# Hybrid attention and DeltaNet block on 8 cores: x and modulation tiles loaded alternately, gates computed in columns, row products of the own query merged

### What is the reference?

```python
c_act = silu(c)
mod = c_act @ w_ada + b_ada                      # 2048 -> 3 * 2048
shift, scale, gate = split(mod, 3)
h = rmsnorm(x, norm_g) * (1 + scale) + shift
p = h @ w_in                                     # q, k, v, z of both branches, f, a, b
# A: forgetting attention, per head
F = cumsum(log_sigmoid(f + b_f))
o = softmax(rms(q) @ rms(k).T * scale + F_i - F_j, causal) @ v
# B: gated DeltaNet, per head, chunks
q, k, v = split(silu(causal_depthwise_conv(qkv)))     # 4 taps
q, k = l2norm(q) * scale, l2norm(k)
g, beta = -exp(A_log) * softplus(a + dt_bias), sigmoid(bt)
gc = cumsum(g in the chunk)
# triangular solve of (I + strict(beta k k.T * decay)), then the scan over chunks
mixed = concat(attention * silu(fz), rmsnorm(delta) * silu(gz))
x = x + gate * (mixed @ w_out)
out = rmsnorm(x, final_g)
```

### What was edited?

The loads of x are issued one by one between those of the modulation tiles, VectorE handles both alternately, and the last part of h is done in two halves. The three row products of the own query become two: one with 264 columns whose moving operand takes h_hi and h_lo together (both now lie in one tensor), and one of 132 columns that adds to the second half; ScalarE and VectorE then add the halves. The gates are turned first and computed with frames on partitions; the cumulative sums are products with a triangular matrix of ones. The delta steps of head 0 are spread otherwise. In the last period the loads and splits of w_out follow tables, the gate and final_g rows are loaded in slots of their own, and GpSimd's products with final_g go to VectorE.

```diff
-        BEGIN_LOADS = (1, 5, 13, 21)
+        BEGIN_LOADS = (5, 9, 20, 26)
...
-            return {16: (0, 1, 2, 3), 18: (17, 4, 5, 6), 19: range(7, 15), 25: (15,), 26: (18, 19), 27: (20, 21),
-                    28: (22, 23)}.get(slot, (slot - 5,) if slot > 28 else ())
+            return {12: (0, 1, 2, 3), 13: (17, 4, 5, 6), 14: range(7, 15), 23: (15,), 28: (18,), 29: (19,), 30: (20,),
+                    31: (21,), 32: (22, 23), 33: (24,), 34: (25, 26), 35: (27,), 36: (28, 29), 37: (30,),
+                    38: (31, 32), 39: (33,), 40: (34, 35)}.get(slot, (slot - 5,) if slot > 40 else ())
...
+        WO_FIRST_LOADS = (19, 21, 23, 25, 27, 28, 29, 30)
+        WO_FIRST_SPLITS = (23, 25, 26, 27, 28, 30, 31, 32)
...
-        GATES_ROWS = 2 + 7 + 4 + NB
-        GATES_SLOT = 14
+        GATES_DVE, GATES_ACT = 2 + 6 + 2 + 5, 5
+        GATES_TURN, GATES_SUM, GATES_STORE = 0, 5, 7
...
-            for tb in range(NB):
+            def load_x(tb):
                 sp.dma_start(x_rows[:, tb, :], x_all[tb]).then_inc(rows_loaded[tb], 16)
+
+            load_x(0)
             for n in range(2 * KT):
-                if n == 4:
-                    sp.wait_ge(x_squared, NB)
+                if n + 1 < NB:
+                    load_x(n + 1)
...
-                for n, (w, h) in enumerate(((hi, h_hi), (hi, h_lo), (lo, h_hi))):
-                    pe.matmul(to[:, 0:P + HALO], w[:, 0:P], h[:, kt, OWN0 - HALO:SEQ], start=(kt == 0 and n == 0),
-                              stop=(kt == KT - 1 and n == 2))
+                own_q = lo_hi[:, :, kt * SEQ + OWN0 - HALO:(kt + 1) * SEQ]
+                pe.matmul(to[:, 0:2 * (P + HALO)], hi[:, 0:P], own_q, start=(kt == 0), stop=False)
+                pe.matmul(to[:, P + HALO:2 * (P + HALO)], lo[:, 0:P], h_hi[:, kt, OWN0 - HALO:SEQ], start=False,
+                          stop=(kt == KT - 1))
...
+                    if m == 0 and slot == GATES_TURN:
                         pe.wait_ge(consts, CONSTS)
-                        pe.wait_ge(gates_dve, GATES_ROWS)
+                        pe.wait_ge(gates_act, 1)
                         for j in range(NB):
-                            mm = pe.transpose(blk(mAB, j)[:, 0:96], blk(g_u[0:96, :], j), ident[0:96, 0:96])
+                            mm = pe.transpose(gate_in[:, j * GATES:(j + 1) * GATES], blk(g_u[0:GATES, :], j),
+                                              ident[0:GATES, 0:GATES])
+                        mm.then_inc(gates_turned, 1)
+                    if m == 0 and slot == GATES_SUM:
+                        pe.wait_ge(dve_consts, 8)
+                        pe.wait_ge(gates_dve, 2 + 6 + 2)
+                        pe.matmul(mD[:, 0:H * NB], upto[:, :], gate_log[:, :, 32:32 + H], start=True, stop=True)
+                        for j in range(NB):
+                            mm = pe.matmul(blk(mAB, j)[0:32 + H, :], gate_log[:, j, 0:32 + H], upto[:, :],
+                                           start=True, stop=True)
                         mm.then_inc(gates_turned, 1)
...
-            for kt in range(KT):
-                mod_tile(2 * kt)
-                if kt == KT - 1:
-                    split_h(kt - 1)
-                mod_tile(2 * kt + 1)
-                mod_cols(kt)
-                if 0 < kt < KT - 1:
-                    split_h(kt - 1)
+            for n in range(2 * KT):
+                if n < NB:
+                    if n == 0:
+                        scale_x(0)
+                    if n + 1 < NB:
+                        scale_x(n + 1)
+                    take_x(n)
+                mod_tile(n)
+                if n % 2 == 1:
+                    mod_cols(n // 2)
+                if NB < n < 2 * KT - 2 and n % 3 != 2:
+                    split_h((n - NB - 1) // 3 * 2 + n % 3)
+            split_h(KT - 2)
...
+                    dve.wait_ge(q_raw_lo, m + 1)
+                    dve.tensor_tensor(q_raw[:, :], to[:, P + HALO:2 * (P + HALO)], q_raw[:, :], ALU.add)\
+                        .then_inc(q_raw_sum, 1)
...
+                if ch < 2:
+                    dve.wait_ge(y_added, 2 * ch + 2)
+                    dve.tensor_tensor(half(y_scaled, ch), yc, half(fg_all[:, :], ch), ALU.mult).then_inc(y_gained, 1)
...
-            for ch in range(0, CHUNKS, 2):
-                dve.wait_ge(y_gained, ch + 1)
-                dve.tensor_scalar(half(y_scaled, ch), half(y_scaled, ch), yrstd, None, ALU.mult).then_inc(y_done_dve, 1)
+            for ch in range(2, CHUNKS):
+                dve.scalar_tensor_tensor(out=half(y_scaled, ch), in0=half(y[:, :], ch), scalar=yrstd,
+                                         in1=half(fg_all[:, :], ch), op0=ALU.mult, op1=ALU.mult).then_inc(y_done_dve, 1)
```

More of the change, by code:

```diff
@@ L112, in hybrid_block @@
         begin.close()
-        x_junk, c_row = ada[:, 4, :], ada[0:1, 5, :]
+        x_junk, c_row = xT[:, :, SEQ - P:SEQ], ada[0:1, 5, :]
         main = ExitStack()
[L116 to L121, removed]
+        H_END, W_END = KT * SEQ, KT * SEQ + W_RING * HALF
+        lo_hi = sb("lo_hi", [P, 2, W_END + OWN_RING * HALF], F32R, main)
+        h_lo, h_hi = (lo_hi[:, i, 0:H_END].rearrange("p (k s) -> p k s", k=KT) for i in range(2))
+        wr_lo, wr_hi = (lo_hi[:, i, H_END:W_END].rearrange("p (a b c) -> p a b c", a=W_RING, b=4) for i in range(2))
+        own_lo, own_hi = (lo_hi[:, i, W_END:].rearrange("p (a b) -> p a b", a=OWN_RING) for i in range(2))
         key_or_t = [sb("key_or_t0", [P, SEQ], F32, main), sb("key_or_t1", [P, SEQ], F32, main)]
@@ L486, in chain_loads @@
             def chain_loads(m, slot):
-                if m == 0 and slot == 15:
-                    sp.wait_ge(gates_dve, GATES_ROWS)
+                if m == 0 and slot == GATES_STORE:
+                    sp.wait_ge(gates_dve, GATES_DVE)
+                    sp.wait_ge(gates_act, GATES_ACT)
                     sp.dma_start(rows_dram[1], g_u[0:H, :]).then_inc(rows_stored, 16)
@@ L604, in _ @@
                         pool.memset(g_u[:, :], 0.0).then_inc(u_zero, 1)
-                    if m == H - 1 and 0 <= slot - 30 < 2 * KT and wo_lo_place(slot - 30)[0] is wo_lo_pool:
-                        split_wo(slot - 30)
+                    if m == H - 1:
+                        for q in wo_splits(slot):
+                            if wo_lo_place(q)[0] is wo_lo_pool:
+                                split_wo(q)
                     if slot == 31:
@@ L611, in _ @@
                         pool.tensor_tensor(b, b, causal_fox[:, :], ALU.add).then_inc(fox_masked, 1)
[L614 to L618, removed]
         @block.tensor
@@ L944, in _ @@
                     act.wait_ge(h_affine, NB * (kt + 1))
+                    act.activation(h_hi[:, kt, :], xT[:, kt, :], ACT.Copy).then_inc(h_hi_done, 1)
                 else:
-                    act.wait_ge(h_last, 1)
-                act.activation(h_hi[:, kt, :], xT[:, kt, :], ACT.Copy).then_inc(h_hi_done, 1)
+                    for g in range(2):
+                        act.wait_ge(h_last, g + 1)
+                        act.activation(half(h_hi[:, kt, :], g), half(xT[:, kt, :], g), ACT.Copy).then_inc(h_hi_done, 1)
                 if kt in BEGIN_SPLITS:
@@ L969, in silu_conv, with gates_first @@
                 act.activation(t, t, ACT.Silu).then_inc(conv_silu, 1)
-            def gates_rows():
-                rows = slice(0, 96)
+            def gates_first():
+                rows = slice(0, GATES)
                 act.wait_ge(begin_used, BEGIN - 1)
@@ L1106, in _ @@
                         log_exp_tables()
+                    if m == 0 and slot == GATES_SUM:
+                        beta_cols()
+                        decay_rows()
                     if m < H - 1:
@@ L1124, in _ @@
                     if m == H - 1:
-                        if slot == 30:
+                        for q in wo_splits(slot):
+                            split_wo(q)
+                        if slot == 29:
                             act.wait_ge(own_used, KT * m + 12)
@@ L1145, in _ @@
             act.wait_ge(y_norm, 2)
-            for ch in range(1, CHUNKS, 2):
+            for ch in range(2):
                 act.wait_ge(y_gained, ch + 1)
@@ L1201, in split_h @@
                     .then_inc(h_lo_done, 1)
[L1203 to L1207, removed]
[L1208 to L1217 removed]
+            dve.wait_ge(silu_c, 2)
+            dve.wait_ge(dve_consts, 10)
+            for n in range(2 * KT):
[11 more added lines that the diff above has]
+            split_h(KT - 2)
             last = KT - 1
@@ L1222, in _ @@
             dve.wait_ge(x_out_dve, NB)
-            xb = blocks(xT[:, last, :])
-            dve.scalar_tensor_tensor(out=xb, in0=xb, scalar=a_col[:, last:KT], in1=spread(s_valid[:, last, :], NB),
-                                     op0=ALU.mult, op1=ALU.add).then_inc(h_last, 1)
-            split_h(last)
+            for g in range(2):
+                xb = blocks(half(xT[:, last, :], g), 4)
+                dve.scalar_tensor_tensor(out=xb, in0=xb, scalar=a_col[:, last:KT],
```

(75 more changed lines are left out.)

132 lines of the change are left out of this document (76 added, 56 removed).

### Where does the old version spend its time?

The page is one execution under the profiler, slowest core; times in us unless marked ns, Lnnn a source line. Parts: engine busy times, 40 slices in busy tenths (PEclk is TensorE's granted clock), DMA queues, the critical chain, the costliest instruction groups (busy, mean ns, idle before and its releaser), DMA issues.

```text
span 1267.6 us, 16285 instructions; the slowest of 8 cores (1255.7 to 1267.6 us)
## 1 busy us (share of the span) xinstructions
PE 1142.0 (90%) x5952; PEld 952.0 (75%) x5952; DVE 772.1 (61%) x1968; ACT 504.1 (40%) x887; POOL 409.6 (32%) x320
## 2 busy tenths in 40 slices
PE   5376678599999999999999999999999999999795
PEld 3354457487888788888888888888888888887673
DVE  3898976944854486448644771378136813681676
ACT  6666553132523242324333432343233323332654
POOL 1212222421345134512441254115511451144334
PEclk9798889789999999999999999999999999999898
DMA  8989804333155314531453133113411341139474
GB/s 270 317 272 300 293 9 125 95 99 92 43 149 142 99 43 114 169 101 42 112 163 116 43 103 106 49 43 100 109 44 40 98 118 36 48 92 241 139 256 137
DMA packets 61041, 157.48 MB, mean 124 GB/s; under 512 B 7305, under 2 KB 7305, under 8 KB 55457
## 3 DMA queue, kind: packets, MB, share of 16 engines
q1 hardware_dynamic: 60962, 156.44, 40.9%
HBM read 155.30 MB, written 1.12 MB: 123 GB/s over the span
## 4 chain that ended last, share of the span: by engine, by line
PE 74%; DVE 14%; DMA 5%; ACT 4%; issue 2%; POOL 0%; SPq 0%; ACTq 0%; DVEq 0%; POOLq 0%
PE ps L654 49%; PE ps L702 5%; DVE ada L1187 4%; PE ps L699 2%; DMA ada<-in_w_mod 2%; PE ps L850 2%; PE ps L756 2%; PE ps L742 2%; DMA own_raw<-in_w_own 2%; PE ps L828 1%; DVE small L1377 1%; PE ps L816 1%; PE ps L752 1%; ACT ada L900 1%; PE ps L771 1%
## 5 line engine op out<-in xcount | busy, mean ns | idle before, releaser
L654 PE MATMUL ps<-h_hi,wr_hi 128*128 128x512 f32 x1008 | 341.0, 420 | 41.1 <-DVE h_lo L1200 30.2
L569 POOL TENSOR_TENSOR wr_lo<-w_raw,wr_hi 128x512 fp32r<-128x512 f32 x120 | 160.8, 1340 | 509.5 <-ACT wr_hi L916 509.5
L654 PE MATMUL ps<-h_lo,wr_hi 128*128 128x512 f32 x1008 | 317.8, 397 | 0.0
L654 PE MATMUL ps<-h_hi,wr_lo 128*128 128x512 f32 x1008 | 314.3, 393 | 0.0
L654 PEld LDWEIGHTS ps<-h_hi,wr_hi 128*128 128x128 f32 x1008 | 175.4, 192 | 75.8 <-issue 51.6
L574 POOL TENSOR_TENSOR own_lo<-own_raw,own_hi 128x512 fp32r<-128x512 f32 x128 | 166.9, 1316 | 182.4 <-ACT own_hi L924 181.9
L654 PEld LDWEIGHTS ps<-h_hi,wr_lo 128*128 128x128 f32 x1008 | 191.5, 190 | 44.1
L654 PEld LDWEIGHTS ps<-h_lo,wr_hi 128*128 128x128 f32 x1008 | 191.8, 190 | 42.7
L924 ACT ACTIVATE own_hi<-own_raw 128x512 fp32r<-128x512 f32 x128 | 80.2, 630 | 197.1 <-DMA own_raw<-in_w_own 194.2
L1021 ACT ACTIVATE small<-ps 128x128 f32<-128x128 f32 x64 | 17.7, 277 | 250.9 <-PE ps L771 250.9
L916 ACT ACTIVATE wr_hi<-w_raw 128x512 fp32r<-128x512 f32 x120 | 74.9, 625 | 70.4 <-DMA w_raw<-in_w_main 70.3
(11 more groups left out here) (242 smaller groups left out, 1858.6 us busy)
## 6 DMA issues: line engine op xcount, KB each, us to landing
ada<-in_w_mod SPq DMA_DIRECT2D x32, 1024.0 KB, 14.7
own_raw<-in_w_own SPq DMA_DIRECT2D x128, 256.0 KB, 4.0
w_raw<-in_w_main SPq DMA_DIRECT2D x126, 256.0 KB, 2.7
mixed<-in_w_gate SPq DMA_DIRECT2D x64, 256.0 KB, 3.3
wo_raw<-in_w_out SPq DMA_DIRECT2D x32, 512.0 KB, 9.4
x_rows<-in_x_all SPq DMA_DIRECT2D x8, 1024.0 KB, 17.1
rows_bc<-rows_scratch SPq DMA_DIRECT2D x16, 512.0 KB, 5.8
own_raw<-in_w_main SPq DMA_DIRECT2D x6, 256.0 KB, 10.2
```

The source lines that it names most:

```text
L569: pool.tensor_tensor(wr_lo[:, i % W_RING, :, :], w_raw[:, i % W_RING, :, :], wr_hi[:, i % W_RING, :, :].bitcast(F32), ALU.subtract).then_i ...
L654: mm = pe.matmul(half(to, g), w, half(h[:, kt, :], g), start=(kt == 0 and n == 0), stop=(kt == KT - 1 and n == 2))
```

### How fast was the old version?

| | |
|---|---|
| median of 3 runs | 1268.13 us (1267.12 to 1273.0) |
| the profiled execution | 1269.31 us |
| span of its slowest core | 1267.6 us |
| TensorE busy | 1142.0 us (90%) |
| VectorE, ScalarE, GpSimd busy | 772.1, 504.1, 409.6 us |
| DMA | 157.48 MB, mean 124 GB/s |
| VectorE waits for x_rstd in the begin | 16.3 us |
| VectorE waits for w_mod tiles | 8.2 us |
| TensorE waits for h_lo | 46.9 us |
| TensorE waits once for the solve of head 0 (g_u) | 12.4 us |
| TensorE waits in the product with w_out (m_lo, wo_lo) | 4.1, 1.6 and 1.6 us |

### What did the forecast say?

TensorE was taken to bound the kernel outside its two ends, VectorE to set the begin's end. Gains of 14 + 14 + 8 + 10 + 4 = 50 us, less 4, gave 1222 us, range 1205 to 1240.

### What happened to the run time?

Run time went down by 0.91%.

The changed kernel takes 1256.87 us (median of 4 runs, 1254.96 to 1258.69) where the kernel before takes 1267.62 us in the same runs (median of 4, 1266.67 to 1273.0). The ratio is 0.9909, 95% interval 0.9884 to 0.9934: 10.8 us faster by the medians and 11.5 us by the ratio, where 46 us were forecast and the range ended at 1240. In a few executions of these kernels the cores of one or both dies ran at a lower granted clock and took up to 1363.57 us; the ratios leave those out, the counts of runs do not. The profiled execution took 1257.14 us; the span of its slowest core is 1255.4 us. TensorE is busy 1140.7 us of it, VectorE 766.3, ScalarE 506.1, GpSimd 397.1.

A forecast was written before the change was run, and what follows sets the result against it.

The forecast's parts named there:

- less 4: Whole kernel: 4 us taken off the 50 us sum of gains for waits that reappear.
- The begin: Start to 164 us: alternating the loads of x and modulation tiles lets VectorE's sums start earlier, a gain of 14 us.
- The strongest way to the other side: ScalarE's gate steps hold up weight splits, late h splits pile up, row products bound by columns: 1272 us; slower 0.01.
- my bound of 149 us: Begin: 42 MB to load, 131 us at 321 GB/s, so no end before about 149 us.
- The gates: Head 0, VectorE's first gate step to the rows' store ending: 26.1 us falls to 12, a gain of 14.
- Behind the solve: Head 0, 237 to 264 us: an earlier solve and matrix steps spread over more slots give back 8 us.
- The own products: Row products: 0.29 us a step becomes about 0.20, times 16 steps times 7 heads, a gain of 10 us.
- The seventh head that I counted: Own products: the gain of 0.09 us times 16 steps was counted for 7 heads that TensorE bounds.
- The last period: End of the kernel: earlier w_out splits and POOL's products moved away may give 4 us.

### Why was the prediction wrong?

The prediction was 1222 us, made of 14 us from the begin, 14 from shorter gates, 8 from less idle time and a higher clock behind the solve, 10 from the own products and 4 from the last period, less 4. The time is 1256.87 us, ratio 0.9909 (0.9884 to 0.9934), some 11 us faster. The direction held; two of the terms did not, and they are the cause of the small gain: the begin gave nothing, and head 0 gave 3.8 us where 22 were forecast. Heads 1 to 6 gave 6.8 us and bear most of what was gained.

**The begin (forecast 14 us, measured 0.0).** The step that failed is "VectorE sets the end of the begin, so its idle time in the first 45 us can be won". VectorE did come through earlier: the low part of h that TensorE waits for last was ready at 156.1 us in place of 161.7 (medians of the cores). But in the new order it comes behind the last two modulation tiles, and TensorE, which waits for it, then has 24 products to do in place of 6. They take 7.7 us in place of 2.1, on core 1 at a granted clock of 0.67 of full speed where the 6 had 1.00. So the begin ends at 164.2 us before and after, and at 164.0 us when the alternate loading alone is undone; then that low part is ready at 162.2 us again and 6 products stand behind it. The strongest way to the other side that I had named, that late splits of h pile up behind the last tile, is close to this, but the sum had no term for TensorE's products there.

Nor could VectorE have won 14 us. With each of its modulation sums cut to half its columns, some 34 us less work, that part is ready only 2.1 us earlier, and the begin still ends at 160.6 us; VectorE then waits for x, for ScalarE and for tiles. Two premises were wrong as well. Until 45 us not only x is loaded: at 280 GB/s some 12.6 MB had come by then, and x, eight loads of 1024 KB, is 8.4 MB of it. The row that I quoted for VectorE's idle time shows the DMA share at 1.00, so the queue was full already. In it alternating made x land later, at 55.7 us, and VectorE finished the first low part at 75.1 us and not at 59.8. And my bound of 149 us was the end of the bytes: on core 1 the DMA share is down to 0.16 between 145 and 150 us, and the begin ends 15 us after that. ScalarE's wait for weight pieces whose ring places TensorE had to free first, 13.1 us, and VectorE's behind it, 6.5 us, may cost 3 us of this: with those splits one part later the waits were 8.1 and 1.0 us and the begin ended at 161.6 us, but begins with the same code differ by as much. What a better order of these last parts would win was not tried.

**The gates (forecast 14 us, their chain gained 13.6).** On core 1 the store of the gate rows ends at 186.95 us in place of 200.52, in the median of the cores 12.1 us earlier; the size was right. The step that failed is that this passes on whole to TensorE. On core 1 the rows landed 10.8 us earlier, as their load took 2.8 us longer, and the first product behind the solve started 8.3 us earlier (241.63 in place of 249.96), as VectorE's steps from the rows to it, the solve with them, took 2.5 us longer; in the median it started 9.9 us earlier. More is lost behind it: the products of the next level, which need a step of VectorE, started only 4.4 us earlier (median; 3.1 on core 1). In the new schedule a step of large products comes in between, and VectorE stood 3.3 to 5.1 us at gate tiles that had not landed, which it did on no core before; with the second half of the schedule put back that wait is gone.

**Behind the solve (forecast 8 us, measured a loss).** The step was that an earlier solve and steps spread over more slots give back idle time and clock. Little of the clock came back: between 237 and 264 us TensorE's granted clock is 0.62 of full speed on core 1 before and after, and 0.69 in place of 0.62 in the median of the cores. TensorE still waits for the solve there, on core 1 6.2 us in place of 12.4, with its small products after it. And the spreading moved work and waits behind slot 32, where TensorE had been busy 59.77 of 60.60 us: that half of head 0 grew from 60.6 to 70.6 us on all cores, on core 1 by 5.6 us in which TensorE is busy and 4.3 us in which it is idle. With the second half of the schedule and the key norm put back and everything else of the change kept, it is 61.2 us, the first half grows by 5.6 us, and the kernel takes 1254.02 us, ratio 0.9869 (0.9852 to 0.9887). So spreading costs about 4 us net, by the scatter of head 0 between kernels 2 to 5. Within the 10 us, five table loads of ScalarE stand in a row, 1.28 us each, where there had been two. With the key norm moved so that three of them vanish the stretch was not shorter (72.4 us); there TensorE's waits for VectorE grew instead, so what the table loads cost stays open. The trace shows such a load at 1283 ns each time; the Trainium skill, "ScalarE activation tables: per-element evaluation and per-set limits", section "What a function is on this engine", gives that figure for a change between sets, and here it agrees.

**The own products (forecast 10 us, measured 8.4 on heads 1 to 6).** The mechanism was right: three row products take 0.28 us in the chain of waits, two take 0.18. With the merged product taken apart again heads 1 to 6 took 771.8 us in place of 763.4, and the whole kernel had the ratio 0.9999 (0.9986 to 1.0011) to the one before; of the 12.8 us that it took more than the changed kernel about 9 stand in heads 1 to 7, and another 3 in a begin that ended later with the same code. So this part is most of what the change is worth. Against the kernel before, heads 1 to 6 gained only 6.8 us, so 1.7 us go to other parts of the change there. The seventh head that I counted is head 7, and its first half became 2.9 us longer. TensorE waits in it for GpSimd's low part of own weights, 1.2 to 3.7 us on each of the eight cores, where before only one core had such a wait (1.5 us). On core 1 GpSimd does this part late, behind a 2.35 us split of w_out that is now there; that was read, not tried. Of the three products of 132 columns the second and third take 0.11 us each in the chain, where the first takes 0.06. The Trainium skill, "TensorE: Matmul & The Clock Gate", section "LDWEIGHTS (loading the stationary operand)", puts a load at its columns over 1.2 in nanoseconds, an estimate of 107 ns for 128 columns; the trace agrees with 0.11 us.

**The last period (forecast 4 us, measured 3.6)** went from 83.8 to 80.2 us. That is near the forecast, but it shows little: six other kernels with the same code there took 79.3 to 83.0 us, so all that can be said is 1 to 5 us, and no run took this part apart.

### What carries over to other kernels?

Idle time of the busiest engine can be won only if what feeds it has time left and if nothing piles up behind it: read the DMA share in the same row, count what the next engine still has to do after the last part, and cut the engine's work in half for one run before reordering around it. A chain that is shortened is worth what reaches the bound engine, so follow it to that engine's first instruction behind it. Moving small steps out of a stretch that waits into one that is already full moves the cost with them; and weight loads on short products are worth counting, as one fewer per step was here the largest gain that a run shows.

### What did the runs show that was not expected?

- Half of the modulation sums of VectorE, 32 operations cut from 2.28 to 1.22 us, moved the end of the begin by less than 7 us of some 165.
- The same begin, unchanged in code, ended at 164.2, 165.4, 167.1 and 167.1 us in four profiles of different kernels.
- VectorE's low part that TensorE waits for last was ready 5.6 us earlier and the begin ended no earlier, as 24 products stood behind it where 6 had stood.
- A longer wait of TensorE for the solve (9.5 us in place of 6.2) went with a shorter head 0 (166.8 in place of 170.6 us), with the steps behind it packed as before.
- The load of the gate rows to all partitions, the same bytes, took 5.5 us in place of 4.0 (medians of the cores; on core 1 6.34 in place of 3.56).
